# A hybrid decoder layer: sample heads in separate rows, and the two key blocks of the window joined by a minimum

**Profiler page.** One profiled execution on the slowest core, in us unless ns is written; L12 is line 12 of the kernel. 1 busy time (PEld: TensorE's weight loads), 2 busy tenths in 40 slices (PEclk: granted clock), 3 DMA queues, 4 the chain that ended last, 5 costly groups with the idle time before them and its releaser, 6 DMA issues.

```text
span 1118.2 us, 25609 instructions
## 1 busy us (share of the span) xinstructions
PE 1093.1 (98%) x9277; PEld 901.0 (81%) x9277; DVE 722.1 (65%) x1873; ACT 441.6 (39%) x1265; POOL 332.6 (30%) x404
## 2 busy tenths in 40 slices
PE   6999999999999999999999999999999999999998
PEld 4877888888888888888877888888888887788887
DVE  6867666666676766666876666566666776754453
ACT  6522212222222222223425556655666665532330
POOL 0013333333333333333531221122112226532331
PEclk9999999999999999999999999999999999999999
DMA  6742011111111110114523511111121134434431
GB/s 205 249 142 96 35 64 66 66 66 56 66 66 66 66 66 35 40 49 173 200 64 130 189 56 61 71 47 56 64 69 48 58 124 160 166 136 147 166 115 77
DMA packets 49390, 108.32 MB, mean 97 GB/s; under 512 B 5088, under 2 KB 17888, under 8 KB 49312
## 3 DMA queue, kind: packets, MB, share of 16 engines
q1 hardware_dynamic: 49328, 107.51, 27.1%
HBM read 70.23 MB, written 38.26 MB: 97 GB/s over the span
## 4 chain that ended last, share of the span: by engine, by line
PE 87%; DVE 5%; DMA 3%; ACT 2%; issue 2%; SPq 0%; POOL 0%; ACTq 0%; DVEq 0%
PE h_bank_a L967 5%; PE h_bank_b L967 5%; PE h_bank_b L969 5%; PE h_bank_a L968 5%; PE h_bank_a L969 5%; PE h_bank_b L968 5%; PE o_bank L2694 5%; PE o_bank L2696 5%; PE o_bank L2695 5%; PE h_bank_t L953 3%; PE a_bank_o L2022 3%; PE a_bank_b L1971 3%; PE a_bank_a L1971 3%; PE a_bank_a L1973 3%; PE a_bank_b L1973 3%; PE a_bank_a L1972 3%
## 5 line engine op out<-in xcount | busy, mean ns | idle before, releaser
L967 PE MATMUL h_bank_b<-h_w_hi,h_h_hi 128*128 128x512 f32 x256 | 106.4, 416 | 1.2 <-DVE h_g L617 1.2
L967 PE MATMUL h_bank_a<-h_w_hi,h_h_hi 128*128 128x512 f32 x256 | 103.1, 403 | 0.0
L969 PE MATMUL h_bank_b<-h_w_hi,h_h_lo 128*128 128x512 f32 x256 | 101.0, 395 | 0.0
L968 PE MATMUL h_bank_b<-h_w_lo,h_h_hi 128*128 128x512 f32 x256 | 100.4, 392 | 0.0
L969 PE MATMUL h_bank_a<-h_w_hi,h_h_lo 128*128 128x512 f32 x256 | 99.9, 390 | 0.0
L968 PE MATMUL h_bank_a<-h_w_lo,h_h_hi 128*128 128x512 f32 x256 | 99.9, 390 | 0.0
L1755 DVE CUSTOM_DVE_ANT_0 a_sm<-a_sc,a_hidden,a_neg_sink 128x272 f32<-128x272 f32 x128 | 57.6, 488 | 58.2 <-PE a_sc L1999 58.2
L1552 ACT ACTIVATE a_prb<-a_sm,a_neg_m 128x256 f32<-128x256 f32 x128 | 64.3, 503 | 41.0 <-DVE a_neg_m L1755 39.2
L1971 PE MATMUL a_bank_a<-a_w_hi,a_h_hi 128*128 128x512 f32 (+1 forms) x208 | 77.9, 375 | 0.4 <-DMA a_h_lo<-h_split 0.4
L1971 PE MATMUL a_bank_b<-a_w_hi,a_h_hi 128*128 128x512 f32 (+1 forms) x200 | 75.5, 377 | 0.0
L1973 PE MATMUL a_bank_a<-a_w_hi,a_h_lo 128*128 128x512 f32 (+1 forms) x208 | 73.6, 354 | 0.0
(11 more groups left out here) (335 smaller groups left out, 3017.2 us busy)
## 6 DMA issues: line engine op xcount, KB each, us to landing
h_split<-h_h_hi SPq DMA_DIRECT2D x17, 512.0 KB, 3.0
h_split<-h_h_lo SPq DMA_DIRECT2D x17, 512.0 KB, 3.8
a_h_hi<-h_split SPq DMA_DIRECT2D x17, 512.0 KB, 3.5
a_h_lo<-h_split SPq DMA_DIRECT2D x17, 512.0 KB, 4.4
h_x<-x_prompt SPq DMA_DIRECT2D x16, 512.0 KB, 3.3
o_m<-mixed SPq DMA_DIRECT2D x16, 512.0 KB, 4.0
o_x<-x_prompt SPq DMA_DIRECT2D x16, 512.0 KB, 4.2
y_prompt<-o_x SPq DMA_DIRECT2D x16, 512.0 KB, 2.6
```

Source lines behind the costliest of these rows:

```text
L967: pe.matmul(out[:, :], h_hi[t.slot][:, k, :], hi, start=(k == 0), stop=False)
L968: pe.matmul(out[:, :], h_hi[t.slot][:, k, :], lo, start=False, stop=False)
L969: ins = pe.matmul(out[:, :], h_lo[t.slot][:, k, :], hi, start=False, stop=(k == KT - 1))
```

**Old kernel.**

| | us |
|---|---|
| median of 3 runs | 1118.86 (1117.51 to 1123.49) |
| the profiled execution | 1119.97, span 1118.2 |
| PE busy | 1093.1 (98%) |
| DVE busy | 722.1 (65%) |
| ACT busy | 441.6 (39%) |
| POOL busy | 332.6 (30%) |
| chain that ended last | PE 87%, DVE 5%, DMA 3%, ACT 2%, issue 2% |

**Task.**

```python
# attention, per block of 128 queries: keys are [meta 16; previous block 128; own block 128]
band = (kk >= N_META) & (kk <= qq) & (qq - kk < WINDOW)        # WINDOW = 128
s = einsum(q, k) * HEAD_DIM ** -0.5
s = where(mask, s, NEG_BIG)
prob = softmax(concatenate([s, sink_col]))[..., :-1]
o = einsum(prob, v)

# HGRN2, per sample and head (4 heads, state 128 x 128)
S = diag(f) @ S + outer(k, v)
o = S.T @ silu(q)
out = rms_norm(o, hg_norm_w) * silu(g)
```

**Patch.** In the attention the scores of the two blocks are joined by an elementwise minimum after the mask (VectorE), so that exponentials, transposes and copies have 128 columns and not 256. After the copy VectorE writes the second block of `PTS` as the first times `in_previous` (-1 where the key belongs to the previous block, else 0), and V of the previous block is replaced by the difference of the two blocks' V. The steps of the gate, of `q_rest` and `place_q` stand at other places of the order.

In the HGRN stage the four heads of the samples' output go to four groups of 32 rows and one group of 128 columns, not to 64 rows and four groups of columns; the square, the norm and the gate of the samples are one instruction each, and the gate is first copied to these rows. State loads are issued one sample later, a first half of work of tile 2 (projection 0) is moved between the samples, and block totals of tile 1 ahead of the samples' mix.

```diff
 def sample_output(b):
-        ins = pe.matmul(bank_o[0:64, h * P:(h + 1) * P], qm[:, h, 64 * b:64 * b + 64], ring[b % 4][:, h * P:(h + 1) * P],
-                        start=(b == 0 and h == 0), stop=(b == NS - 1), skip_group_check=True)
+        ins = pe.matmul(bank_o[32 * h:32 * h + 32, 0:P], qm[:, h, 32 * b:32 * b + 32], ring[b % 4][:, h * P:(h + 1) * P],
+                        start=(b == 0), stop=(b == NS - 1), skip_group_check=True)
...
+            sample_output(4)
+            sample_outer(6)
+            pe.wait_ge(v_copied, 2)
+            project(t2, bank_a, 0, (0,))
+            sample_output(5)
+            sample_outer(7)
             pe.wait_ge(h_low, 6)
+            project(t2, bank_a, 0, (1,)).then_inc(f_proj, 1)
+            sample_output(6)
...
 # sync: state loads
-                if b + 4 < NS:
-                    sp.wait_ge(s1_stored[b % 4], 16)
-                    sp.wait_ge(so_mm, b + 1)
-                    sp.dma_start(by_head(ring[b % 4]), by_key(state[b + 4])).then_inc(st_loaded[b % 4], 16)
+                if 1 <= b < NS - 3:
+                    sp.wait_ge(s1_stored[b - 1], 16)
+                    sp.wait_ge(so_mm, b)
+                    sp.dma_start(by_head(ring[b - 1]), by_key(state[b + 3])).then_inc(st_loaded[b - 1], 16)
...
 # attention, scalar
-                    act.activation(PRB[j % 2][:, i, :], SM[j % 2][:, i, META:KEYS], ACT.Exp, ...)
+                    act.activation(PRB[j % 2][:, i, :], SM[j % 2][:, i, META:META + P], ACT.Exp, ...)
...
-                act.activation(PTS[:, :, :, j % 2, :], pt[:, :, 0:2 * P].rearrange("p a (b q) -> p a b q", b=2),
-                               ACT.Copy).then_inc(p_placed, 1)
+                act.activation(PTS[:, :, 0, j % 2, :], pt[:, :, 0:P], ACT.Copy).then_inc(p_placed, 1)
...
 # attention, vector: end of maxima(t, j), and new functions
+                dve.tensor_tensor(SM[j % 2][:, :, META:META + P], SM[j % 2][:, :, META:META + P], SM[j % 2][:, :, META + P:KEYS],
+                                  ALU.min).then_inc(m_ready, 1)
+            def place_previous(t, j):
+                dve.wait_ge(p_placed, 8 * (t.n - 1) + 2 * j + 1)
+                dve.tensor_tensor(PTS[:, :, 1, j % 2, :], PTS[:, :, 0, j % 2, :], in_previous[:, :].unsqueeze(1).to_broadcast([P, KVH, P]),
+                                  ALU.mult).then_inc(p_placed, 1)
...
+                    dve.tensor_tensor(V_diff[:, :], vals(t), V[1 - t.slot][:, :], ALU.subtract)
...
             def iteration(t0, t1, t2, last, mask):
+                denominators(last)
                 gate_plus(t0)
+                place_previous(last, 3)
                 maxima(t0, 0, mask)
+                gate_recip(t0, 0)
                 place_v(t0)
+                k_stats(t1)
+                gate_recip(t0, 1)
                 maxima(t0, 1, mask)
+                place_previous(t0, 0)
+                k_norm(t1)
+                o_norm(last)
                 maxima(t0, 2, mask)
+                place_previous(t0, 1)
+                q_stats(t1)
                 gate_recip(t0, 2)
+                q_norm(t1)
                 maxima(t0, 3, mask)
                 sink_add(t0)
+                place_previous(t0, 2)
                 gate_recip(t0, 3)
                 gate_mul(t0)
+                q_rest(t1)
...
 # attention, tensor
                 for i in range(2):
-                    pe.transpose(pt[:, i, 0:P], PRB[j % 2][:, i, 0:P], ident[:, :])
-                    ins = pe.transpose(pt[:, i, P:2 * P], PRB[j % 2][:, i, P:2 * P], ident[:, :])
+                    ins = pe.transpose(pt[:, i, 0:P], PRB[j % 2][:, i, :], ident[:, :])
...
-                        ins = pe.matmul(bank_o[c, 2 * a * P:2 * (a + 1) * P], V[block][:, c],
+                        ins = pe.matmul(bank_o[c, 2 * a * P:2 * (a + 1) * P], (V[t.slot], V_diff)[block][:, c],
```

More of the change, by code:

```diff
@@ L115, in hgrn_stage @@
         h_lo = [sb(f"h_lo{i}", [P, KT, P], F32R) for i in range(2)]
-        MIX_S = sb("mix_s", [64, HW])
+        MIX_S = sb("mix_s", [P, HW])
+        mix_q, g_q = MIX_S[:, 0:P], MIX_S[:, P:2 * P]
         junk_x = sb("junk_x", [P, D], BF16)
@@ L272, in sync @@
             for b in range(4):
+                if b == 2:
+                    load_x(tile(0, 2))
                 sp.wait_ge(w_ready, 3 * KT + 5 + b)
                 sp.dma_start(by_head(ring[b]), by_key(state[b])).then_inc(st_loaded[b], 16)
-            load_x(tile(0, 2))
             store_h(tile(0, 1))
@@ L280, in sync @@
                 sp.dma_start(by_key(new_state_sample[b]), by_head(ring[b % 4])).then_inc(s1_stored[b % 4], 16)
-                if b + 4 < NS:
-                    sp.wait_ge(s1_stored[b % 4], 16)
-                    sp.wait_ge(so_mm, b + 1)
-                    sp.dma_start(by_head(ring[b % 4]), by_key(state[b + 4])).then_inc(st_loaded[b % 4], 16)
+                if 1 <= b < NS - 3:
+                    sp.wait_ge(s1_stored[b - 1], 16)
+                    sp.wait_ge(so_mm, b)
+                    sp.dma_start(by_head(ring[b - 1]), by_key(state[b + 3])).then_inc(st_loaded[b - 1], 16)
             sp.wait_ge(mix_done, 1)
-            sp.dma_start(mixed_sample[:, HW:D], MIX_S[sample_rows, :]).then_inc(mix_stored, 16)
+            for h in range(HH):
+                sp.dma_start(mixed_sample[:, HW + h * P:HW + (h + 1) * P], mix_q[32 * h:32 * h + NS, :]).then_inc(
+                    mix_stored if h == HH - 1 else rest_stored, 16)
             store_h(tile(0, 2))
@@ L306, in sync @@
             sp.dma_start(by_key(new_state), by_head(S)).then_inc(rest_stored, 16)
-            sp.wait_ge(rest_stored, 16)
+            sp.wait_ge(rest_stored, HH * 16)
             for i in range(4):
@@ L455, in k_copy, with square_o @@
                 act.activation(KN[:, :], bank_t[:, :], ACT.Copy).then_inc(k_nat, 1)
-            def square_o(n, rows=P):
+            def square_o(n):
                 act.wait_ge(o_mm, n + 1)
@@ L460, in square_o @@
                 wait(act, o_squared, n)
-                for h in range(HH):
-                    ins = act.activation(junk_o[0:rows, h * P:(h + 1) * P], bank_o[0:rows, h * P:(h + 1) * P], ACT.Square,
-                                         accum_out=oss[0:rows, h:h + 1])
+                for h in range(1 if isinstance(n, int) and n == 0 else HH):
+                    ins = act.activation(junk_o[:, h * P:(h + 1) * P], bank_o[:, h * P:(h + 1) * P], ACT.Square,
+                                         accum_out=oss[:, h:h + 1])
                 ins.then_inc(o_squared, 1)
@@ L517, in scalar @@
             gates(tile(0, 1))
-            act.wait_ge(qm_done, 1)
+            act.wait_ge(s_placed, 1)
             q0_copy(tile(0, 1))
-            square_o(0, 64)
+            square_o(0)
             def iteration(t0, t1, t2, tail=True, ahead=True, more=True):
@@ L725, in o_var, with mix @@
                 dve.tensor_scalar(ovar[:, :], oss[:, :], 1.0 / P, EPS, ALU.mult, ALU.add).then_inc(ovar_done, 1)
-            def mix(n, g, out, rows):
+            def mix(n, g, out):
                 dve.wait_ge(orstd_done, n + 1)
@@ L732, in mix, with sample_gates, sample_mix @@
                     c = slice(h * P, (h + 1) * P)
-                    ins = dve.scalar_tensor_tensor(out[0:rows, c], bank_o[0:rows, c], orstd[0:rows, h:h + 1], g[0:rows, c],
-                                                   ALU.mult, ALU.mult)
+                    ins = dve.scalar_tensor_tensor(out[:, c], bank_o[:, c], orstd[:, h:h + 1], g[:, c], ALU.mult, ALU.mult)
                 ins.then_inc(mix_done, 1)
+            def sample_gates():
+                dve.wait_ge(g_done, 1)
+                for h in range(HH):
+                    ins = dve.tensor_copy(g_q[32 * h:32 * h + 32, :], G[0][SROW:SROW + 32, h * P:(h + 1) * P])
+                ins.then_inc(s_placed, 1)
+            def sample_mix():
+                dve.wait_ge(orstd_done, 1)
+                dve.wait_ge(s_placed, 2)
+                dve.scalar_tensor_tensor(mix_q, bank_o[:, 0:P], orstd[:, 0:1], g_q, ALU.mult, ALU.mult).then_inc(mix_done, 1)
             def split_weights(c, chunks=range(KT)):
@@ L827, in vector @@
             dve.wait_ge(w_ready, 4 * KT)
-            dve.memset(LV[:, :, :], 0.0).then_inc(zeroed, 1)
+            dve.memset(qm, 0.0).then_inc(zeroed, 1)
             dve.wait_ge(q0_done, 1)
             dve.wait_ge(zeroed, 3)
-            dve.tensor_copy(qm[:, :, SROW:SROW + 65 * (NS - 1) + 1:65],
-                            Qz[:, :].rearrange("p (h t) -> p h t", h=HH)[:, :, SROW:SROW + NS]).then_inc(qm_done, 1)
+            dve.tensor_copy(qm[:, :, 0:33 * (NS - 1) + 1:33],
+                            Qz[:, :].rearrange("p (h t) -> p h t", h=HH)[:, :, SROW:SROW + NS]).then_inc(s_placed, 1)
             dve.wait_ge(s_mm, 1)
@@ L835, in vector @@
             sample_state(0)
-            g_mul(tile(0, 0))
-            x_var(tile(0, 2))
             for b in range(1, NS):
@@ L840, in vector @@
                     sample_key(b + 1)
+                if b == 6:
```

(113 more changed lines are left out.)

17 lines of the change are left out of this document (9 added, 8 removed).

**Effect.** The edit hardly moved the run time (-0.28%).

The kernel after takes 1116.03 us (median of 13 runs, 1113.34 to 1118.09) against 1119.47 us before in the same series; the ratio is 0.9972, 95% interval 0.9963 to 0.9981. That is 3.4 us less, where 16 were predicted, and above the top of the range (1111).

What follows compares the result with a forecast made beforehand. The prediction took TensorE as the bound in the attention, with no idle time there. Its terms, -13.8 + 2.6 - 3.5 - 1 = -15.7 us, gave 1103 us, range 1096 to 1111.

Steps and rivals of the forecast that it cites:

- The transposes are worth 13.8 us: Attention, TensorE: half the transposes of the probabilities go, 0.22 us a step of one head pair, 13.8 us over 16 tiles.
- VectorE's added steps cost 2.6 us with the start and the tail: Attention: VectorE's new steps fit its idle time; 0.1 us a tile, 1.6 us in all, plus 1 us for start and tail.
- 1 us for the start and the tail: Attention: an allowance of 1 us lost at the start and tail of the stage, part of the 2.6 us added.
- the strongest rival: Attention: VectorE's in-order queue turns late, TensorE waits 1.2 us or more a tile; +5.4 us, 1124 us; slower given 0.02.
- Heads side by side save 3.5 us: HGRN samples: output takes a third of 1.02 us, freeing 5.4 us; 3.5 counted, as VectorE's states and state transfers pace it.
- The projection and the block totals fill waits, 1 us: HGRN stage: the moved projection and block totals now fill waits of TensorE, saving 1 us.

**Why the prediction was wrong.**

It said 1103 us; 1116.03 us was measured. The main cause of the measured outcome is two places in the order of work, not the size of what was removed. First, in five tiles at the end of the attention the splits of the output weights stand ahead of VectorE's new masked product. Second, a projection that had covered a chain of ScalarE and VectorE behind the samples was moved away from there. With the splits moved to the middle of the tile and the projection moved back behind the samples, the same change takes 1101.72 us. Moving the splits alone gives 8.4 us (1107.62), moving the projection back alone 5.8 us (1110.21).

- **"The transposes are worth 13.8 us": right in size.** A tile of the attention's loop went from 22.35 to 21.50 us, 0.85 us, times 16 tiles is 13.6. That is already net of all that VectorE's new steps cost in the loop.
- **"VectorE's added steps cost 2.6 us with the start and the tail": this is the step that failed in the attention.** The prediction allowed 0.1 us of waiting a tile, 1.6 us in all, from a tile of the loop, and 1 us for start and tail. In the loop the allowance was even too high: TensorE is busy for all of 650 to 800 us. But tiles 10 to 14 are written out because the output stage puts work into them, and there three splits, 1.90 us together on VectorE, stood ahead of the last step's masked product. TensorE waited 1.50 us in each of four of those tiles and 2.10 us in the next; with the waits at other places, the product with V waited 11.4 us in all, and 4.2 us is what the changed attention brings by itself (1114.84 us). Moving the splits took the waits from 11.4 to 3.3 us with no work less. The prediction named the chain (denominators, gate's step, masked product) and did not look at what else stands in it where the loop ends. The kernel said so: the query's two steps went to the end of the iteration, while the `yield` for the other stage stayed behind it.
- **"1 us for the start and the tail": too little as well.** Tile 2 took 25.94 us from turn to turn and not 22.89. The samples' gate product on VectorE stands in the same chain there: ScalarE waited 1.62 us for it before it could copy the tile's gate and then the probabilities that the masked product reads, and TensorE waited 1.90 us and then ran at half the clock for some 3 us. The same wait of 1.90 us is in all six kernels with this attention, but the half clock behind it in only three of the traces: there the tile took 25.94 to 26.08 us, in the other three 24.42. No run moved this step. The line of ScalarE in the kernel after:

```profile
607.78 0.60 ACT L1553 ACTIVATE a_g<-a_bank_a 128x512 f32<-128x512 f32 x1 [1.62 <-DVE a_s_nat L1959]
```

- **It also named the strongest rival, a VectorE queue that turns late, but gave it to every tile.** The prediction's price for it was 1.2 us or more in every tile; TensorE waited for the masked product in eight places only, in six of them for more than 1.2 us. Whether VectorE was full there was a fair question (42.27 of 50 us); the run with the splits moved says it was not.
- **"Heads side by side save 3.5 us": right in direction, a little small.** A sample's output fell from 1.02 to 0.35 us, 2.9 times, or 5.4 us for eight. The time fell by 4.6 us with the projection behind the samples (1114.84 to 1110.21) and by 5.0 us with it among them (1121.07 to 1116.03); the pairs differ in the outputs and in what was changed with them, the order of VectorE's steps, the block totals and the state loads. The reason for counting 3.5 and not 5.4, that VectorE's states and the state transfers would set the pace, is not seen: TensorE waited for no state among the samples. The Trainium skill (TensorEngine Tiling (Array Packing), Theoretical Speedup) gives a speedup of up to 4 times for a small dimension of 32 or less. The trace stays within that: 2.9 times.
- **"The projection and the block totals fill waits, 1 us": wrong in sign.** Moved among the samples, the projection costs 6.2 us with the old outputs (1114.84 to 1121.07) and 5.8 us with the new (1110.21 to 1116.03). There was little to fill: among the samples TensorE had waited 1.25 us, for the third sample, and 0.34 us, for the last, and the projection was put in at the seventh. It had also been covering ScalarE's and VectorE's chain behind the samples (keys, decays, levels, the gate's product). Without it TensorE waits 0.88, 1.83 and 2.87 us, and then runs 12 matmuls at half the clock, 0.43 us apart and not 0.23, 2.4 us more. The prediction looked at the waits that the projection was moved to and not at what it left behind. The block totals, which stand in the same term, were not moved by themselves.
- **The clock was left out, and its share stays open.** At 50 to 90 us the granted clock was 0.80 after and 0.96 before. Not all of that is the change: with the HGRN stage of before and only the attention changed it was 0.87 in the same window. The Trainium skill (TensorE: Matmul & The Clock Gate, Part 1) says that the clock is set by how busy TensorE has been recently. The trace agrees with that for the fall at 80.6 us of the kernel after, behind the waits of 0.88 and 1.83 us; the fall at 66.9 us came with no wait before it, only 8-row products, short outputs and transposes. How much of the 5.8 us is waiting and how much clock was not separated. The traces point to the waits: the kernel after has 5.6 us of them behind the samples, the one with the projection put back 0.65 us, while the clock at 50 to 95 us is 0.81 and 0.85, an estimated 1.8 us of full speed (0.04 of 45 us).

**What to carry to other kernels.**

Where one iteration is shared by a loop and by tiles written out with another stage's work put in, check a new tight chain in both, and look at each place at which foreign work may enter; a step that has 0.3 us to spare can't have 1.9 us of someone else's work ahead of it in its queue. Before an independent piece of TensorE's work is moved to fill a wait, ask which chain of the other engines it was covering where it stood. When a change holds several parts, run them one by one in a two by two table: here +5.8 and -4.6 us looked like nothing.

**What the runs showed of the hardware.**

- Four products of 32 columns side by side with 128 rows took 0.35 us, where four of 64 columns one after another took 1.02 us.
- The stretch of the samples ran at half the clock for some time in every one of the seven traces, with the old outputs and with the new, and where it did differed between two kernels with the same HGRN instructions (61 to 64 us, and 59 to 69; in both TensorE had waited 1.2 us for VectorE at 57 us). At the lower level eight 8-row products took 2.07 us and not 1.15. With the projection behind the samples and the outputs side by side the fall came at 63.4 us, with no wait of TensorE over 0.20 us since 50 us. Whether the shorter outputs bring such falls about is not shown.
- Behind the same wait of 1.90 us in tile 2 of the attention TensorE's clock fell in three traces and stayed full in three, which makes 1.5 us of difference between traces of kernels that are alike there.
- VectorE's minimum of 256 columns took 0.42 us, but 0.79 us in the fourth step of a tile, when GpSimd's product of 1.30 us ran at the same time. That was not tested further.

The lines of the last point, in the timeline of the kernel after:

```profile
776.48 1.30 POOL L1487 TENSOR_TENSOR a_q_nat<-a_q_nat,a_qnw 128x512 f32<-128x512 f32 x1 [0.80 <-DVE a_q_nat L1754]
...
777.27 0.79 DVE L1792 TENSOR_TENSOR a_sm<-a_sm 128x256 f32<-128x256 f32 x1
```
